# Memory key and value products moved to the last units of the sampled attention, values joined in pairs

**Profiler page.** How to read it: one execution, slowest core, us unless ns; L and a number is a source line. 1 busy time by engine, 2 the same in 40 slices (tenths; PEclk the granted TensorE clock), 3 DMA queues, 4 the chain that set the end, 5 groups by cost and what they waited for, 6 DMA issues and landing times.

```text
span 2470.2 us, 48570 instructions
## 1 busy us (share of the span) xinstructions
PE 2410.5 (98%) x18591; PEld 2262.9 (92%) x18591; DVE 1453.7 (59%) x2659; ACT 953.7 (39%) x2018; POOL 1130.0 (46%) x821
## 2 busy tenths in 40 slices
PE   7999999999999999999999999999999999999998
PEld 7999999999999988666778999889999999999998
DVE  6644545467883647765777771443764445446786
ACT  6323333343340335555543330342532333334335
POOL 2657777787823250002120222012375777777770
PEclk9999999999999999999999999999999999999999
DMA  4112323254332122006564311431111232325432
GB/s 126 35 52 91 103 90 103 91 171 147 113 109 81 43 77 71 1 1 265 188 229 127 135 46 59 147 125 47 44 42 54 82 112 81 116 86 171 148 104 79
DMA packets 191280, 246.59 MB, mean 100 GB/s; under 512 B 9768, under 2 KB 152457, under 8 KB 186262
## 3 DMA queue, kind: packets, MB, share of 16 engines
q1 hardware_dynamic: 187007, 205.11, 26.8%
q0 software_dynamic: 3584, 37.75, 3.9%
q10 hardware_dynamic: 543, 1.69, 0.2%
HBM read 197.93 MB, written 42.80 MB: 97 GB/s over the span
## 4 chain that ended last, share of the span: by engine, by line
PE 58%; ACT 3%; DVE 2%; issue 1%; POOL 0%; ACTq 0%; DVEq 0%
PE ps L1421 6%; PE ps L1416 6%; PE ps L1420 5%; PE ps L423 4%; PE ps L424 4%; PE ps L420 4%; PE ps L1523 2%; PE ps L1527 2%; PE ps L1526 2%; PE ps L2758 2%; PE ps L2728 2%; PE ps L2773 1%; PE ps L2740 1%; PE ps L2939 1%; PE ps L2869 1%; PE ps L3070 1%
## 5 line engine op out<-in xcount | busy, mean ns | idle before, releaser
L1416 PE MATMUL ps<-op_hi_S,home_hi 128*128 128x264 f32 x1280 | 364.2, 285 | 0.0
L1421 PE MATMUL ps<-op_hi_S,home_lo 128*128 128x264 f32 x1280 | 364.0, 284 | 0.0
L1420 PE MATMUL ps<-op_lo_S,home_hi 128*128 128x264 f32 x1280 | 363.6, 284 | 0.0
L1814 DVE TENSOR_TENSOR ps<-st_copy,ps 128x264 f32<-128x264 f32 x196 | 85.6, 437 | 333.5 <-PE ps L1421 294.1
L1416 PE MATMUL ps<-op_hi_A,home_hi 128*128 128x264 f32 x960 | 273.4, 285 | 0.0
L1420 PE MATMUL ps<-op_lo_A,home_hi 128*128 128x264 f32 x960 | 272.9, 284 | 0.0
L1421 PE MATMUL ps<-op_hi_A,home_lo 128*128 128x264 f32 x960 | 272.8, 284 | 0.0
L2417 POOL CAST w_hi<-w_raw 128x1024 fp32r<-128x1024 f32 x40 | 41.9, 1048 | 492.4 <-PE ps L420 174.8
L1951 POOL TENSOR_TENSOR home_lo<-home_v,home_hi 128x512 fp32r<-128x512 f32 x160 | 212.3, 1337 | 73.7 <-ACT home_hi L1543 73.7
L1421 PEld LDWEIGHTS ps<-op_hi_S,home_lo 128*128 128x128 f32 x1280 | 240.9, 188 | 0.0
L1420 PEld LDWEIGHTS ps<-op_lo_S,home_hi 128*128 128x128 f32 x1280 | 240.9, 188 | 0.0
(11 more groups left out here) (438 smaller groups left out, 6529.2 us busy)
## 6 DMA issues: line engine op xcount, KB each, us to landing
g_v<-g_keep SPq DMA_DIRECT2D x56, 528.0 KB, 3.7
f_raw<-in_ffn_w_gate SPq DMA_DIRECT2D x44, 512.0 KB, 3.9
f_raw<-in_ffn_w_up SPq DMA_DIRECT2D x44, 512.0 KB, 4.0
g_keep<-st SPq DMA_DIRECT2D x16, 1320.0 KB, 6.0
f_raw<-in_ffn_w_down SPq DMA_DIRECT2D x28, 512.0 KB, 4.4
g_keep<-st SPq DMA_DIRECT2D x16, 528.0 KB, 2.7
span_raw<-in_ffn_w_down SPq DMA_DIRECT2D x16, 512.0 KB, 5.6
ring<-in_cache_mem_k SPq DMA_DIRECT2D x16, 512.0 KB, 4.7
```

What stands on the lines that cost most here:

```text
L1416: mm = pe.matmul(out, w, xhi[:, k, q], start=self.STARTS[unit] and k == 0, stop=False, skip_group_check=True)
L1420: pe.matmul(out, w, xlo[:, k, q], start=False, stop=False, skip_group_check=True)
L1421: mm = pe.matmul(out, lo, xhi[:, k, q], start=False, stop=self.STOPS[unit] and k == KH - 1, skip_group_check=True)
L1814: dve.tensor_tensor(out, a, b, op).then_inc(self.evicted, 1)
```

**Old kernel.**

| | us |
|---|---|
| median of 3 runs | 2475.71 (2475.56 to 2475.95) |
| the profiled execution's own time | 2472.32 |
| its span, first to last instruction | 2470.2 |
| TensorE busy | 2410.5 (98% of the span) |
| VectorE busy | 1453.7 (59%) |
| ScalarE busy | 953.7 (39%) |
| GpSimd busy | 1130.0 (46%) |
| TensorE's mean granted clock | 0.995 |

**Computes.**

```python
def memory_kv(mem, mem_norm, w_mk, w_mv):
    B = mem.shape[0]
    mn = rmsnorm(mem, mem_norm)
    mk = (mn @ w_mk).reshape(B, N_MEM, MEM_HEADS, MEM_HEAD_DIM)
    mv = (mn @ w_mv).reshape(B, N_MEM, MEM_HEADS, MEM_HEAD_DIM)
    return mk, mv
```

**Patch.**

`MEM_UNIT = 11`. Pairs 0 to 7 stand in units 11 to 18, one in each; units 6, 8 and 10 have none. In units 11 to 15 the pieces stand after turns 3, 5, 7 and 8, odd units too. `mem_back` and `mem_natural` stand in units 12 to 15 (they were in 7, 9, 11 and 13). A piece of values is now four matmuls of 256 columns for both blocks of the pair at once (`mem_values`). ScalarE takes a pair out behind all turns of a unit, so in unit 16 behind the third exponential. The weights of pairs 4 and 6 get a place of their own, `mem_w6`, in the slot of page 11. `CONV_TURNS` and VectorE's order are as they were.

```diff
+MEM_UNIT = 11
...
+        mem_w6 = at("mem_w6", [P, 2, 1024], c_off[1] + 8192)
...
+        def mem_landed(n, p):
+            return (mem_w_in[n], 16 * (p + 1 if p < 4 else 5 + p // 7)) if p not in (4, 6) else (aux_landed, 16 * (p + 2))
+
+        def page_read(h):
+            return pv_done, h + 1
...
             def mem_weights(u):
-                if u >= 2:
+                if 2 <= u < KC:
                     sp.wait_ge(mkv_mm, u - 1)
+                elif u >= KC + 2:
+                    sp.wait_ge(mkv_mm, u // 2 * 2 - 2)
...
-            for u in range(10):
+            for u in range(KC):
                 mem_weights(u)
-            sp.wait_ge(pv_done, UNITS - SLOTS + 1)
+            sp.wait_ge(*page_read(11))
             sp.dma_start(wv_raw[:, :, :], a["w_v_up"][0].rearrange("(k p) h d -> p k (h d)", p=P)).then_inc(aux_landed, 16)
-            for u in range(10, 2 * KC):
+            for u in range(KC, 2 * KC - 2):
                 mem_weights(u)
             sp.wait_ge(sc_mm, UNITS)
+            mem_weights(14)
+            mem_weights(15)
             w_out.loads(sp, 0)
...
+            def mem_values(p, piece):
+                t, first = piece // 2, 4 * (piece % 2)
+                out = ps[:, 3, t * 256:(t + 1) * 256].rearrange("p (u f) -> p u f", u=2)
+                if piece == 0:
+                    pe.wait_ge(*((mkvt_act, p) if p == 4 else (mkv_ev, p)))
+                    pe.wait_ge(*mem_landed(0, p))
+                    pe.wait_ge(*mem_landed(1, p))
+                w = mem_w6 if p in (4, 6) else mem_w
+                for k in range(first, first + 4):
+                    mm = pe.matmul(out, mem_t[:, k, t * P:(t + 1) * P], w[:, :, k * P:(k + 1) * P], start=(k == 0), stop=(k == KC - 1))
+                if piece == 3:
+                    mm.then_inc(mkv_mm, 2)
...
-                if h % 2 == 1 and 7 <= h <= 13 and i == 1:
-                    mem_back((h - 7) // 2)
-                at = (0, 2, 4, 7) if h % 2 == 0 else (1, 3, 4, 7)
-                if i in at and (h >= UNITS or h >= 6 and h % 2 == 0):
-                    p, piece = (h - 6) // 2 if h <= UNITS else h - UNITS + 5, at.index(i)
-                    mem_product(2 * p + piece // 2, piece % 2)
+                if MEM_UNIT < h <= MEM_UNIT + 4 and i == 1:
+                    mem_back(h - MEM_UNIT - 1)
+                at = (3, 5, 7, 8) if h < UNITS else (0, 2, 4, 7) if h % 2 == 0 else (1, 3, 4, 7)
+                if h >= MEM_UNIT and i in at:
+                    p, piece = h - MEM_UNIT, at.index(i)
+                    if p < 4:
+                        mem_product(2 * p + piece // 2, piece % 2)
+                    else:
+                        mem_values(p, piece)
...
-                    if h % 2 == 1 and 7 <= h <= 13 and i == 1:
-                        mem_natural((h - 7) // 2)
-                    if h % 2 == 0 and 6 <= h <= UNITS and i == 7:
-                        mem_taken((h - 6) // 2)
-                if h > UNITS:
-                    mem_taken(h - UNITS + 5)
+                    if MEM_UNIT < h <= MEM_UNIT + 4 and i == 1:
+                        mem_natural(h - MEM_UNIT - 1)
+                if h >= MEM_UNIT:
+                    mem_taken(h - MEM_UNIT)
```

More of the change, by code:

```diff
@@ L563, in slot @@
             return h % SLOTS, 16 * (h // SLOTS + 1)
+        def mem_landed(n, p):
+            return (mem_w_in[n], 16 * (p + 1 if p < 4 else 5 + p // 7)) if p not in (4, 6) else (aux_landed, 16 * (p + 2))
+        def page_read(h):
+            return pv_done, h + 1
         X_STEPS = 2 * QT
-        ring_in = [(mem_w_in[0], 16 * KC), (mem_w_in[1], 16 * KC), (pages_in, 16 * HALF_PAGES), (gains_in_d, 16 * 11),
+        ring_in = [(mem_w_in[0], 16 * 6), (mem_w_in[1], 16 * 6), (pages_in, 16 * HALF_PAGES), (gains_in_d, 16 * 11),
                    (ropes_in, 16 * ROPE_DMAS), (x_landed[0], 16 * 3), (x_landed[1], 16 * 2)]
@@ L2142, in hybrid_layer @@
             mm_done, taken = OutProjection.mm_done, OutProjection.taken
-            landed = [(aux_landed, 16 * 4), (x_back, 16)]
+            landed = [(aux_landed, 16 * 8), (x_back, 16)]
             mm, at = NTT * OutProjection.BLOCKS, 2 * NTT + NTT * OutProjection.BLOCKS
@@ L2337, in mem_weights @@
             def mem_weights(u):
-                if u >= 2:
+                if 2 <= u < KC:
                     sp.wait_ge(mkv_mm, u - 1)
+                elif u >= KC + 2:
+                    sp.wait_ge(mkv_mm, u // 2 * 2 - 2)
                 w = a["w_mk" if u < KC else "w_mv"][0].rearrange("(k p) f -> p k f", p=P)
-                sp.dma_start(mem_w[:, u % 2, :].rearrange("p (k f) -> p k f", k=KC), w[:, :, (u % KC) * P:(u % KC + 1) * P])\
-                  .then_inc(mem_w_in[u % 2], 16)
-            for u in range(10):
+                home = mem_w6 if u // 2 in (4, 6) else mem_w
+                sp.dma_start(home[:, u % 2, :].rearrange("p (k f) -> p k f", k=KC), w[:, :, (u % KC) * P:(u % KC + 1) * P])\
+                  .then_inc(aux_landed if u // 2 in (4, 6) else mem_w_in[u % 2], 16)
+            for u in range(KC):
                 mem_weights(u)
-            sp.wait_ge(pv_done, UNITS - SLOTS + 1)
+            sp.wait_ge(*page_read(11))
             sp.dma_start(wv_raw[:, :, :], a["w_v_up"][0].rearrange("(k p) h d -> p k (h d)", p=P)).then_inc(aux_landed, 16)
-            for u in range(10, 2 * KC):
+            for u in range(KC, 2 * KC - 2):
                 mem_weights(u)
             sp.wait_ge(sc_mm, UNITS)
+            mem_weights(14)
+            mem_weights(15)
             w_out.loads(sp, 0)
@@ L2930, in mem_product @@
                 if half == 0:
-                    pe.wait_ge(mem_w_in[n], 16 * (p + 1))
+                    pe.wait_ge(*mem_landed(n, p))
                     if n == 0:
[L2933 to L2940, removed]
+                        pe.wait_ge(*((memt_dve, 4) if p == 0 else (mkvt_act, p)))
+                for k in range(4 * half, 4 * half + 4):
+                    mm = pe.matmul(ps[:, 3, n * N_MEM:(n + 1) * N_MEM], mem_w[:, n, k * P:(k + 1) * P], mem_t[:, k, :],
+                                   start=(k == 0), stop=(k == KC - 1))
                 if half:
                     mm.then_inc(mkv_mm, 1)
+            def mem_values(p, piece):
[10 more added lines that the diff above has]
+                    mm.then_inc(mkv_mm, 2)
             def mem_back(p):
@@ L2993, in values_up @@
             def values_up():
-                pe.wait_ge(aux_landed, 16 * 4)
+                pe.wait_ge(aux_landed, 16 * 8)
                 pe.wait_ge(ol_done, 2 * DEC_BATCH)
```

**Forecast.** TensorE's own work was taken to bound units 6 to 18. Emptied units +9.2 us, gains -2.5 and new waits +0.1 sum to +6.8 (bounds +4.8 to +8.8), giving 2482.5 us, range 2477 to 2487.5, slower with 0.76.

**Outcome.** Run time stayed within half a per cent, up by 0.36%.

| | before | after |
|---|---|---|
| median of 7 runs each, same comparison, us | 2473.33 (2470.66 to 2475.95) | 2482.65 (2478.89 to 2485.96) |
| ratio, with its 95% interval | | 1.0036 [1.0027, 1.0046] |
| profiled execution, us | 2472.32 | 2478.89 |
| its span, us | 2470.2 | 2476.9 |
| TensorE's mean granted clock in it | 0.995 | 0.994 |

The change is slower, by some 8.9 us by the ratio (6.7 to 11.4). In the profiled execution the span is 6.7 us longer. The stretch of units 6 to 18 runs from 1184.65 to 1357.63 us, so 172.98 us in place of 165.74: 7.2 longer, all that the span shows and a little more. In what follows the stretch is the measure of an edit, since it is free of what happens elsewhere in a kernel of 2.47 ms.

A forecast was written before the change was run, and what follows sets the result against it.

The forecast's parts named there:

- even units, three: Units 6, 8 and 10 without pairs: about 0.9 us of TensorE waits in each, part of the +9.2 us.
- odd units, three waits: Units 7, 9 and 11: TensorE waits about 2.2 us in each at L2858 for VectorE's `d_sums`.
- values joined and unit 16: Joined value pieces -1.0 us over 16 pieces; unit 16's new order on ScalarE and earlier chain -0.6 us.
- units 11, 13 and 15: A piece between the two `d_probs` removes three TensorE waits of 0.30 us for ScalarE's copy `p_tr`: -0.9 us.
- new waits of the late units: Units 12 to 15: pairs wait for the copy of turned keys, at most 0.3 us each, 0.1 in all.
- clock: Rival: TensorE's clock falls after the new waits, 1.6 us a time, 4.8 us more for three, 2487.3 us; chance 0.10.
- The debt: Units 6 to 11: VectorE's fixed steps, no longer hidden by a pair, cost 3.1 us per pair of units, +9.2 us.
- The rival of the uncollected debt: VectorE is ahead by `d_sums`, so only the even units' own wait is paid: +0.2 us, 2475.9 us; chance 0.10.
- The even unit's 0.9: Wait in each emptied even unit, from VectorE's biases, ScalarE's exponentials and key copies, as in unit 2: about 0.9 us.
- spacing rule of the Trainium skill: Weight load and matmul together set short matmuls' spacing; 128 pairs fewer would save some 3.2 us, sum +4.6.
- ScalarE's exchange: Unit 16: third exponential no longer behind `mv_x`, so `d_sums` for unit 17 comes 0.4 us earlier, bound by VectorE's three steps.
- The -0.6 for unit 16: Unit 16: `d_sums` 0.4 us earlier, and the chain ahead of it some 0.2 us earlier through shorter pieces.

The follow-up runs named there:

- steps moved to late units: Changed kernel with six VectorE convolution steps moved from units 6, 8 and 10 (three left in each) to units 12, 13 and 14; 2473.8 us, ratio 1.0004 against before.
- run with both, pairs in place: Kernel before, pairs in old places, with joined values and unit 16's third exponential ahead of `mv_x`; 2475.29 us in one run, stretch 164.41 us.
- six steps: Changed kernel with one convolution step more in each of units 6, 8 and 10, taken from units 12, 13 and 14; 2489.3 us in one run.
- the fastest version: Run with both, plus second `d_probs` of odd units after turn 6 and convolution steps of units 16 to 18 dealt otherwise; 2469.47 us, ratio 0.9978 against before.
- waits filled: Changed kernel with eight unused matmuls of 256 columns ahead of `d_probs_new` in units 7, 9 and 11; 2483.03 us, ratio 1.0036.
- steps into the odd unit: Changed kernel with two convolution steps of each of units 6, 8 and 10 moved into the odd unit behind; 2478.09 us in one run.

**Why the prediction was right.**

It said 2482.5 us (2477.0 to 2487.5), slower with 0.76; the median is 2482.65. The direction, the place and the mechanism hold. That the medians agree to 0.15 us is luck: the forecast added 6.8 to a base of 2475.71 from three runs, and with seven the base is 2473.33, 2.4 lower, while the loss is 8.9 by the ratio, just above the forecast's +4.8 to +8.8. The two misses cancel. In the profiled executions the loss in the span is 6.7. Term by term, on the stretch:

| term | said | measured | from |
|---|---|---|---|
| even units, three | +2.7 | +2.6 | 8.33 and twice 8.39 against 14.44 - 4 x 1.73 = 7.52 |
| odd units, three waits | +6.5 | +6.3 | 2.15, 1.99 and 2.15, after against steps moved to late units |
| values joined and unit 16 | -1.6 | -1.3 | run with both, pairs in place |
| units 11, 13 and 15 | -0.9 | -1.9 | 12.34 + 6.92 - 18.73 = 0.53 each, and 0.32 more in unit 13 |
| new waits of the late units | +0.1 | 0 | no such row |
| clock | 0 | +1.7 | unit 9: 15.99 - 12.34 - 1.99 |
| sum | +6.8 | +7.4 | the stretch itself: +7.2 |

*The debt.* The forecast put `d_probs_new` at T + 11.0 of the even unit's start. It was at 1195.62 - 1184.65 = 10.97, 1218.34 - 1207.47 = 10.87 and 1242.88 - 1231.85 = 11.03. The even units were to last 8.4 and last 8.33 to 8.39. The rival of the uncollected debt falls on the one point that was named for it, `d_sums` at less than 8.9 us after T. It came at 1195.32, so 10.7 after. That VectorE's order is fixed was the reason, and the runs with three and with six steps move the wait to nothing and by 1.3 us.

*The even unit's 0.9.* The size holds, 0.81 in unit 6. Row to row the wait for `c_t` costs 0.48 of it: the second group of scores starts 1191.98 - 1190.64 = 1.34 us after the `kr_t` row, where it took 0.86 before. The step on `nm_row` costs 0.2 in small delays around its row that the waits of TensorE do not list; the last 16 turned blocks take 0.15 more than between pieces. That is the forecast's list in part: ScalarE's key copies and VectorE's maxima. What slows the blocks was not tried.

*The late units.* Here a term was too small. The waits for `p_tr` went in units 11, 13 and 15 as said (two are left among the odd units from 7 on, in units 7 and 9). But a pair put into unit 11 adds 6.39 us, less by 0.53 than its four pieces. The forecast priced the wait by its bracket, 0.30. Row to row it is more: in unit 7 `p_soft` starts 1198.99 - 1198.09 = 0.90 us after the turned blocks ahead of it, in unit 11, behind a piece, 0.44. That is 0.46, and the group itself gives back 0.05. Unit 13 had also been 0.32 longer than the other odd units with `mem_back` (13.10 against 12.78) before, and is no longer: it lasts 19.17 as unit 15 does. Why it was longer stays open.

*Joining.* The trace gave -1.0 and that is what it was. By the spacing rule of the Trainium skill (TensorE: Matmul & The Clock Gate, Back-to-back issue gap) the sum would have been 2.2 lower. The trace doesn't agree: a piece went from 1.78 to 1.73 and the stretch by 1.0, not by the 3.2 that the rule gives for 128 loads fewer, and the measurement decides.

*Unit 17.* The sum had ScalarE's exchange at -0.4 of a wait of 1.26, which leaves 0.86, and 0.88 was measured. But the list of what would show it said "no longer in unit 17", which its own sum denies. VectorE's three steps end it now. The -0.6 for unit 16 also counted 0.2 us twice: the chain's earlier start through shorter pieces is already in the -1.0 for joining. With joined values the exchange gives 0.36, so the two make -1.3 and not -1.6.

*The clock.* This is what the forecast left at nothing in its sum. The prediction gave it 0.10 as a rival, since an idle time of 2.28 us had kept the clock and one of 2.91 had not the earlier trace rows. In the stretch of the profiled execution it fell once, after 1.83 us, and cost 1.67 us; the rival's price of 1.6 a fall was right, its chance too low. The six other executions of the changed kernel have spans of 2479.4 to 2484.1 at mean clocks of 0.990 to 0.993, against 2476.9 at 0.994 in the profile, so they probably lost more to the clock, in these or in other stretches; which, no trace tells. The loss by the clock also stands in for gains that were larger than said (5.6 us of work and waits against 6.8).

No page landed late: no wait of TensorE on a DMA shows in the stretch, though unit 8 is 6 us shorter.

**What to carry to other kernels.**

Filler that stands in a unit may hide another engine's fixed work, which no wait in the trace tells. Before it is moved out, add up from the unit's start what each other engine does before the next point where it is waited for, and move that work along in the same proportion: here two of five steps moved with the pairs took away three waits of 6.3 us together, and with them the clock's 1.7. And where a change combines a move with local improvements, price the improvements in the old places too; here they alone, completed by a later `d_probs`, made the fastest version.

**What was not expected of the hardware.**

Within one execution TensorE's granted clock stayed at 1.00 after waits of 1.98 us in units 7 and 11 and fell to the lower level after one of 1.83 us in unit 9. One and the same wait, 2.3 us for `q_all` near 962 us, stands in all ten profiled executions of this case: the granted clock of the two to four us behind it was 0.50 to 0.53 in three (steps to the late units, waits filled, both improvements) and 1.00 in the seven others. Another, of 2.8 us for `x_res` near 2270 us, stands in all ten too: 0.50 and 0.74 behind it in two (both improvements, steps into the odd unit), 1.00 in eight. After waits of 3.15 to 3.30 us it fell three times of three. So between 1.83 and 2.8 us the length of the idle time alone doesn't decide it, and two rows, as the prediction used, don't settle it. Nor does a fall need such a wait: from 1124 to 1128 us the granted clock was 0.50 to 0.90 in all ten executions, and the longest idle time of TensorE listed from 1108 us on is 1.36 us. What decides was not found.

A fall cost 1.7 us in unit 9 after the change, and 1.55 to 2.2 with six steps. Repeated runs of one kernel lie over 5 to 12 us, for the falls or for other reasons; an edit worth 1 us was seen in the stretch of a trace and hardly in a median.
